# An encoder layer on eight cores: order of the second tile's first steps and of the last tile's gates, and a place for each state

## What was changed

In the second tile's norm, the squares of each half wait until x times g of the same four k is written; its first projection is split, so that each of the 8 matmuls waits for its own k alone; and two more projection groups of the first tile run before the statistics matmul. The two states have a place each in SBUF. In the last tile, all sums of squares but the last are added by VectorE instead of VectorE or GpSimd, and one k more is added there, so that TensorE sums two buffers instead of three; the embedding groups of d = 0 and 1 are put ahead of the gates of d = 3 and 4, and the others two steps ahead of their use; the final sums are spread differently over the steps; the stores go out one k at a time, in an order of their own, instead of in five pieces.

```diff
--- before.py
+++ after.py
@@ -443,11 +443,12 @@
         c.hcv = piece("hcv", 4, n + 2)
         c.acc = piece("acc", 2, n)
         c.dT = piece("dT", 4, n, 2)
+        so_o = so_at[tag]
         c.so = vf32(so_o, 68).rearrange("p (c n) -> p c n", c=4); pg.place(("so", tag), so_o, 272)
         return c
 
     CP_o = r.p
-    so_o = ARENA_BYTES - 320
+    so_at = {"p": ARENA_BYTES - 320, "s": ARENA_BYTES - 640}
     CP = make_ctx("p", TM)
     CS = make_ctx("s", NSAMP)
 
@@ -547,6 +548,8 @@
         def pre(self):
 
             t, n = self.t, self.n
+
+            then = [("H", HA[t], k) for k in range(KD)] if t == 1 and self.full else None
             self.rt, self.rk = self.slot()
             self.src, self.sk = self.rt, self.rk
             adders = "pool" if self.full else ("pool", "dve")
@@ -554,9 +557,12 @@
             xv = X[t] if self.full or t else X[0][:, :, NHALO:TW0]
             for h in range(2):
                 base, keys = 4 * h * TM, [("sq", 0, 2 * h), ("sq", 0, 2 * h + 1)]
-                pg.op("act", lambda e, h=h, base=base: e.activation(out=SQA[:, base:base + 4 * n].rearrange("p (k n) -> p k n", k=4),
-                                                                    in_=xv[:, 4 * h:4 * h + 4, :], func=AF.Square),
-                      c_act(4 * n), reads=[("x", t, 4 * h + i) for i in range(4)], writes=keys)
+                def square(e, h=h, base=base):
+                    out, src = SQA[:, base:base + 4 * n].rearrange("p (k n) -> p k n", k=4), xv[:, 4 * h:4 * h + 4, :]
+                    if e is nc.vector:
+                        return e.tensor_tensor(out=out, in0=src, in1=src, op=ALU.mult)
+                    return e.activation(out=out, in_=src, func=AF.Square)
+                pg.op("act", square, c_act(4 * n), reads=[("x", t, 4 * h + i) for i in range(4)] + (then[4 * h:4 * h + 4] if then else []), writes=keys)
                 for m in (2 * n, n):
                     pg.op(adders, lambda e, m=m, base=base: e.tensor_tensor(out=SQA[:, base:base + m], in0=SQA[:, base:base + m],
                                                                             in1=SQA[:, base + m:base + 2 * m], op=ALU.add),
@@ -574,8 +580,8 @@
             n = self.n
             self.square(k, ("act", "pool"))
             if 1 <= k <= top:
-                pg.op(("dve", "pool"), lambda e: e.tensor_tensor(out=self.at(0), in0=self.at(0), in1=self.at(k), op=ALU.add),
-                      (c_dves(n), c_pool(n)), reads=[("sqk", 0), ("sqk", k)], writes=[("sqk", 0)])
+                pg.op("dve", lambda e: e.tensor_tensor(out=self.at(0), in0=self.at(0), in1=self.at(k), op=ALU.add),
+                      c_dves(n), reads=[("sqk", 0), ("sqk", k)], writes=[("sqk", 0)])
 
         def known(self, b):
             ri = self.rk[1]
@@ -647,11 +653,10 @@
                     pg.op("dve", lambda e, k=k: e.scalar_tensor_tensor(out=xs(t, k), in0=xs(t, k), scalar=gcol[:, g, k:k + 1],
                                                                        in1=PS[b][:, 0:n], op0=ALU.mult, op1=ALU.mult),
                           c_dve(n), reads=[("x", t, k), ("ps", b), ("cst",)], writes=[("x", t, k)])
-            for ks in ((0, 1), (2, 3), (4, 5), (6,), (7,)):
-                lo, hi = ks[0], ks[-1] + 1
-                pg.dma("sp", lambda e, lo=lo, hi=hi: e.dma_start(
-                    out=yt[t][:, lo * n:hi * n].rearrange("p (k n) -> p k n", k=hi - lo), in_=X[t][:, lo:hi, :]), (hi - lo) * n / 2.0,
-                    reads=[("x", t, k) for k in ks], store=True)
+
+            for k in (0, 2, 1, 4, 6, 3, 7, 5):
+                pg.dma("sp", lambda e, k=k: e.dma_start(out=yt[t][:, k * n:(k + 1) * n], in_=X[t][:, k, :]), n / 2.0,
+                       reads=[("x", t, k)], store=True)
 
         def y(self, shared=()):
 
@@ -897,7 +902,7 @@
         held = []
         for i in range(lo, hi):
             kind, c = ZORDER[i]
-            b = zmm(t, kind, c, split=(t == 0 and i == 0))
+            b = zmm(t, kind, c, split=(t < 2 and i == 0))
             held.append((kind, c, b))
             kept.add(b)
         return held
@@ -957,8 +962,9 @@
     N1[1].xg()
     N1[1].pre()
     held = zhold(1, 0, 2)
+    zrun(0, 10, 12)
     N1[1].S()
-    zrun(0, 10, 14)
+    zrun(0, 12, 14)
     zflush(1, held)
     zrun(0, 14, 16)
     zrun(1, 2, 16)
@@ -1094,37 +1100,49 @@
     for d in range(KD):
         dgroup([prev[0]], 4, d)
         N.xg((d,))
-        N.chunk(d, 5)
+        N.chunk(d, 6)
         if d >= 2:
             part(d - 2)
     sb = nextbank()
     kept.add(sb)
     part(6)
     N.onesum(sb, 0, True, False)
-    N.onesum(sb, 6, False, False)
+    N.onesum(sb, 7, False, True)
     part(7)
-    N.onesum(sb, 7, False, True)
     N.known(sb)
-    kept.discard(sb)
+
+    def embed(d):
+
+        b = cple(4, d)
+        kept.add(b)
+        pled.append(b)
+
     def hold4(d):
         b = nextbank()
         kept.add(b)
         held.append(cgate(4, d, range(KD), b))
-    for d in range(G, 6):
-        hold4(d)
+    pled = []
+    for d in range(2):
+        embed(d)
+        hold4(G + d)
+    kept.discard(sb)
     N, sb = NL[4], None
     for d in range(KD):
-        cev(4, d, (cple(4, d), held[d]), inps=d >= 6, load=N.load if d == 7 else None)
+        if d + 2 < KD and d != 5:
+            embed(d + 2)
+        cev(4, d, (pled[d], held[d]), inps=d >= 6, load=N.load if d == 7 else None)
         kept.discard(held[d])
-        if d < 2:
-            hold4(6 + d)
-        N.square(d, ("act", "pool") if d < 4 else ("act",) if d < 6 else ("pool",) if d == 6 else ("dve",))
-        if d == 4:
+        kept.discard(pled[d])
+        if d + 5 < KD:
+            hold4(d + 5)
+        if d == 5:
+            embed(7)
             sb = nextbank()
             kept.add(sb)
-        if d >= 4:
-            N.onesum(sb, d - 4, d == 4, False)
-    for k in range(4, KD):
+        N.square(d, ("act", "pool") if d < 5 else ("act",) if d < 6 else ("pool",) if d == 6 else ("dve",))
+        if d >= 5:
+            N.onesum(sb, d - 5, d == 5, False)
+    for k in range(3, KD):
         N.onesum(sb, k, False, k == 7)
     N.finish(sb, (1, 3, 5))
```

## What the kernel has to compute

```python
def _rms(x, g):
    x32 = x.astype(jnp.float32)
    y = x32 * lax.rsqrt(jnp.mean(x32 * x32, axis=-1, keepdims=True) + EPS) * g.astype(jnp.float32)
    return y.astype(x.dtype)
...
    h = _rms(x, g_mix)
    z = h @ w_in                                                        # (B, L, IN_COLS)
    ...
    a, new_conv = _conv_mix(bg, cg, v, conv_hist, w_conv)
    b, new_pool = _pool_mix(u, pool_hist, start, w_pool, pool_scale)
    x = x + jnp.concatenate([a, b], axis=-1) @ w_out
    f = jax.nn.relu(_rms(x, g_mlp) @ w_up)
    x = x + (f * f) @ w_down
    x = x + (p @ w_ple) * jax.nn.sigmoid(_rms(x, g_ple) @ w_ple_gate)
    return x, new_conv, new_pool
```

## The kernel as it stood

| what | before |
|---|---|
| time, median of 3 runs | 757.51 us (756.08 to 758.86) |
| the profiled execution: its time, the span of its slowest core (core 1) | 758.38 us, 756.8 us |
| spans of the eight cores | 751.8 to 756.8 us |
| granted TensorE clock of the eight cores | 0.989 to 0.993 |
| busy, core 1: PE, DVE, ACT, POOL | 727.7, 502.1, 317.7, 222.5 us |
| granted clock, 33.7 to 37.3 us, 37.3 to 40, 40 to 42, 42 to 44.5, 44.5 to 47 | 0.54, 0.98, 0.70, 0.56, 1.00 |
| chain of waits, whole span | PE 90%, DMA 6%, the rest 4% |
| last tile: wait of PE for the sum of squares, at 727.49 us | 0.80 us |
| last stores: five, issued by SP | from 749.99 us, 3.52 us |

### Profiler output for the unedited kernel

One profiled execution on the slowest core, in us unless ns is written; L12 is line 12 of the kernel. 1 busy time (PEld: TensorE's weight loads), 2 busy tenths in 40 slices (PEclk: granted clock), 3 DMA queues, 4 the chain that ended last, 5 costly groups with the idle time before them and its releaser, 6 DMA issues.

```text
span 756.8 us, 12655 instructions; the slowest of 8 cores (751.8 to 756.8 us)
## 1 busy us (share of the span) xinstructions
PE 727.7 (96%) x4022; PEld 400.4 (53%) x4022; DVE 502.1 (66%) x870; ACT 317.7 (42%) x536; POOL 222.5 (29%) x242
## 2 busy tenths in 40 slices
PE   4889999999899999999999999999999999999994
PEld 2345555555455555555555555555555555555552
DVE  3578677887465666566566576666766766677644
ACT  3446526443672112112212236734534634845364
POOL 3437342751020000000000020223823643361644
PEclk9999999999999999999999999999999999999998
DMA  9996000025429334443233333333574893387502
GB/s 168 212 182 220 22 1 2 1 38 98 93 36 165 72 56 70 79 76 58 56 56 58 56 60 73 72 77 56 136 134 77 139 215 63 56 171 154 147 1 91
DMA packets 13825, 68.04 MB, mean 90 GB/s; under 512 B 1728, under 2 KB 3904, under 8 KB 8512
## 3 DMA queue, kind: packets, MB, share of 16 engines
q0 software_dynamic: 8064, 49.96, 37.9%
q1 hardware_dynamic: 5696, 17.27, 6.6%
HBM read 108.59 MB, written 8.59 MB: 155 GB/s over the span
## 4 chain that ended last, share of the span: by engine, by line
PE 90%; DMA 6%; issue 1%; ACT 1%; DVE 1%; POOL 1%; POOLq 0%; SPq 0%; DVEq 0%; ACTq 0%
PE ps L811 29%; PE ps L799 29%; PE ps L686 13%; PE ps L773 7%; PE ps L828 7%; DMA arena<-xt 3%; PE ps L821 2%; PE ps L613 1%; DMA arena<-w_in 1%; DMA st_p<-arena 1%; PE ps L600 1%; PE ps L760 0%; ACT arena L514 0%; POOL arena L577 0%; POOL arena L644 0%
## 5 line engine op out<-in xcount | busy, mean ns | idle before, releaser
L767 DVE TENSOR_TENSOR arena<-arena,ps 128x416 f32<-128x416 f32 x360 | 210.0, 586 | 45.4 <-PE ps L773 11.2
L811 PE MATMUL ps<-arena 128*128 128x416 bf16 x1280 | 236.3, 339 | 0.0
L799 PE MATMUL ps<-arena 128*128 128x416 bf16 x1280 | 233.4, 341 | 2.0 <-DVE arena L802 2.0
L799 PEld LDWEIGHTS ps<-arena 128*128 128x128 bf16 x1280 | 125.6, 98 | 105.2 <-issue 7.7
L804 ACT ACTIVATE arena<-arena 128x416 bf16<-128x416 f32 x160 | 86.5, 547 | 223.4 <-DVE arena L802 223.0
L811 PEld LDWEIGHTS ps<-arena 128*128 128x128 bf16 x1280 | 125.2, 98 | 100.5 <-issue 1.2
L802 DVE SCALAR_TENSOR_TENSOR arena<-ps,arena 128x416 f32<-128x416 f32 x160 | 94.1, 590 | 104.8 <-PE ps L799 93.7
L686 PE MATMUL ps<-arena 128*128 128x416 bf16 (+1 forms) x640 | 125.4, 347 | 6.5 <-DMA arena<-w_in 3.8
L686 PEld LDWEIGHTS ps<-arena 128*128 128x128 bf16 x640 | 63.3, 99 | 62.0 <-issue 14.1
L561 POOL TENSOR_TENSOR arena<-arena 128x416 f32<-128x416 f32 (+1 forms) x47 | 67.0, 1434 | 92.4 <-DVE arena L561 58.9
L514 ACT ACTIVATE arena<-arena 128x416 bf16<-128x416 f32 (+1 forms) x120 | 71.1, 635 | 15.7 <-PE ps L811 5.7
(11 more groups left out here) (76 smaller groups left out, 445.4 us busy)
## 6 DMA issues: line engine op xcount, KB each, us to landing
arena<-w_up POOLq DMA_DIRECT2D x19, 1024.0 KB, 9.3
arena<-w_down POOLq DMA_DIRECT2D x19, 1024.0 KB, 8.9
yt<-arena SPq DMA_DIRECT2D x19, 416.0 KB, 5.8
arena<-xt SPq DMA_DIRECT2D x8, 832.0 KB, 8.3
arena<-w_in POOLq DMA_DIRECT2D x8, 512.0 KB, 19.8
arena<-w_out POOLq DMA_DIRECT2D x2, 1024.0 KB, 42.0
arena<-w_gate POOLq DMA_DIRECT2D x1, 2048.0 KB, 18.0
arena<-xt SPq DMA_DIRECT2D x4, 432.0 KB, 7.4
```

What stands on the lines that cost most here:

```text
L767: pg.op("dve", lambda e: e.tensor_tensor(out=xs(t, d), in0=xs(t, d), in1=PS[b][:, 0:TS[t]], op=ALU.add), c_dve(TS[t]), reads=[("ps", b), ( ...
L799: pg.op("pe", [lambda e, k=k: e.matmul(PS[b][:, 0:TS[t]], lhsT=UPB[j % 2][:, k, c * 128:(c + 1) * 128], rhs=hs(t, k), start=(k == 0), stop ...
L811: pg.op("pe", [lambda e, i=i, j=j, w=w, k=k: e.matmul(PS[b][:, 0:TS[t]], lhsT=DNB[j % 2][:, k, d * 128:(d + 1) * 128], rhs=FT[w % NFT][:, ...
```

## On the chip

About level: a run takes 0.47% less time than it did.

The changed kernel takes 753.82 us (median of 6 runs, 753.66 to 754.69) against 756.6 us for the kernel before in its 6 runs: a ratio of 0.9953, with an interval of 0.9938 to 0.9969. By the medians it is faster by 2.8 us, by the ratio by some 3.5 us (2.3 to 4.7), and the time lies 0.8 us above the range that was given.

What follows compares the result with a forecast made beforehand. TensorE, busy 727.7 of 756.8 us, was taken as the bound. Gains of 2.9, 3.7 and 2.5 us sum to 9.1, off 757.5: 748.4; allowing for new waits, 749.5 us, range 746.0 to 753.0.

Steps and rivals of the forecast that it cites:

- The second tile: Second tile's start: x times g first and a split projection remove TensorE's 2.69 us wait; two groups ahead, 2.9 us gained.
- GpSimd's sums near 44.2, where the statistics matmul stood already: Second tile's norm: Square ends near 40.0 us, GpSimd's sums near 44.2; two projection groups moved ahead fill the time.
- The states: State stores: a place each removes VectorE's 6.60 us wait, TensorE's 2.05 us loss and about 1.7 us of slow matmuls: 3.7 us.
- The last tile: Last tile: earlier sum of squares, embedding matmuls in front and finer stores together gain 2.5 us.
- the sum of squares comes about 1 us sooner: Last tile: without GpSimd's adds the sum of squares comes about 1 us sooner.
- with them in front the chain starts earlier: Last tile: embedding matmuls run at 734.41 us; put in front, GpSimd's chain of 1.04 us additions, ending at 743.56, starts earlier.
- The finer stores: Last tile's end: finer stores counted within the 2.5 us in all; the prediction gives them no size of their own.
- The way to slower that was named: Missing gate banks, add-backs delayed by VectorE's sums, and a statistics matmul wait dropping the clock: 760 us; slower given 0.04.
- The lack of a bank for the last gates: Last tile, part of the way to slower: held embedding banks leave the last gates without a bank.

## Afterwards

### Why the prediction was wrong

The forecast was a faster kernel, 749.5 us; it is faster, at 753.8. The main cause of the measured outcome is two gains off TensorE's waits, of 1.9 us (a place for each state, run alone: ratio 0.9975) and 1.4 us (the last tile's part alone: 0.9982), beside a third change that brought nothing (the second tile's part alone: 0.9997).

**The second tile, forecast 2.9 us, measured none.** With x times g ahead of the Square, TensorE was to come two projection groups further before the statistics matmul, the one that sums this tile's squares, and that matmul was to stay where it was. The step that failed is "GpSimd's sums near 44.2, where the statistics matmul stood already". Counted from the landing of the second half of the tile's x that is 8.2 us; the matmul stood at 10.0 us. The sum had taken the Square and GpSimd's three additions back to back. In the trace of the changed kernel the Square ends 0.4 us later than that, because ScalarE puts another operation of 0.59 us ahead of it, and from its end to the end of the sums it takes 5.5 us instead of 4.2. On five cores, the slowest among them, GpSimd's queue holds another small operation between the additions, which waits 1.0 us for VectorE; VectorE had taken 2.33 us for an instruction whose median in that execution is 0.58 us, during GpSimd's addition of 1.94 us. On the other three cores the addition itself takes 2.4 us, and the sums take 5.1 to 5.3 us.

The price could be read before the change. In the trace of the kernel before, on core 1, the Square ends at 37.71 us and the sums 6.15 us later, at 43.86, with the same wait of 1.00 us in GpSimd's queue:

```profile
37.86 1.94 POOL L561 TENSOR_TENSOR arena<-arena 128x832 f32<-128x832 f32 x1 [0.90 <-ACT arena L557]
...
40.57 1.06 POOL L561 TENSOR_TENSOR arena<-arena 128x416 f32<-128x416 f32 x1
42.63 0.22 POOL L730 TENSOR_TENSOR arena<-arena 128x16 bf16<-128x16 f32 x1 [1.00 <-DVE arena L753]
42.80 1.06 POOL L564 TENSOR_TENSOR arena<-arena 128x416 f32<-128x416 f32 x1
```

From the forecast end of the Square, 40.0 us, these 6.15 us lead to 46.1 us, 10.1 us after x; on the five cores the sums ended 9.9 us after x.

So TensorE does the two groups that were moved ahead and then stands 2.56 us on the slowest core. Where the clock drops behind this wait (0.63 and 0.69 in the next 5 us of that core), the first tile ends 18.5 us after x, against 18.07 us before; the five cores whose clock stays up gain about 1.3 us. That the sums' lateness gave the gain back is shown by a kernel that puts the statistics matmul two more groups later: the matmul again stands 10.0 us after x, the wait is gone, the tile ends 14.8 us after x, and the kernel takes 0.9914 of the time of before. With it the whole change brings 6.5 us, of the 8.0 that were forecast.

The Trainium skill ("SBUF — State Buffer", section "SBUF: two separate sides") says that GpSimd and VectorE share a pair of ports as an exclusive lock, which the one that starts first holds for a whole instruction, and which VectorE needs, among other cases, when it reads two inputs from SBUF. The trace agrees: VectorE's slow instruction reads two SBUF inputs, starts 0.06 us after GpSimd's addition starts and ends 0.45 us after it ends. The traces also hold the one without the other. In the changed kernel this VectorE instruction runs 128 times on 128x416 elements over the eight cores. In 64 of them no long GpSimd addition overlaps it, and it takes 0.58 to 0.60 us. In 61 it starts behind an addition of 0.9 us or more and ends 0.45 us after that addition's end, however early it started. In the last three, at this place on cores 0, 1 and 2, the two start within 0.02 us of each other; then VectorE takes 0.58 us and the addition 2.4 us instead of 1.94, as on core 0:

```profile
38.40 0.58 DVE L728 SCALAR_TENSOR_TENSOR arena<-arena 128x416 bf16<-128x416 f32 x1
38.42 2.37 POOL L567 TENSOR_TENSOR arena<-arena 128x832 f32<-128x832 f32 x1
```

**The states, forecast 3.7 us, measured 1.9.** The sum had TensorE's wait for the first state's store, 2.05 us, and its slow matmuls behind it, 1.7 us. The mechanism was right: with the place alone changed, the wait for the store disappears on every core, and the stretch (64 matmuls of the first up-projections) takes 11.83 us on all eight. The term was mis-sized. It was read from the slowest core, where the clock dropped to 0.72 behind the wait and the stretch took 15.7 us. The other seven needed 12.3 to 13.5 us; their gain is 0.4 to 1.7 us. When the slowest core loses its extra, the next one sets the time, and that one was only 1.4 us shorter (755.4 against 756.8 us).

**The last tile, forecast 2.5 us, measured 1.1 in the changed kernel's stretches and 1.4 in the time with this part alone.** One number held: the sum of squares comes about 1 us sooner. From the start of the last down-projections to ScalarE's root of that sum it takes 12.65 us instead of 13.62. But the reason given, that GpSimd's adds go, was not the cause, so the size came out by luck: with VectorE's added sums the first ones matmul (one of those that sum the squares over the partitions) comes 0.25 us later, not sooner. The gain is that one pair of ones matmuls is saved, 0.7 us, and that three gate matmuls, 0.5 us, now run behind the last pair and not ahead of it.

The step that failed is "with them in front the chain starts earlier", as a gain of its own: with the embedding matmuls in front of the gates, GpSimd's chain of additions was taken as the limit. It did move forward, and the last squares with it. But TensorE has 79 matmuls to do between the first ones matmul and the last, and in the changed kernel it does them without a wait, so the 17.6 us are its work. Of the 1.65 us gained there, 0.7 us is the saved pair, and the rest is closed gaps. The last squares are done about 740.3 us, and the final root starts at 743.15, when TensorE has got to the end of its ones matmuls. Leaving out three of the eight pairs of ones matmuls shortened the stretch by 1.15 us, and then TensorE waited for the squares.

The finer stores, a part of those 2.5 us, brought nothing: with five stores put back the end stays 10.39 us after the last ones matmul. The span ends when GpSimd's closing instruction is done, 8.0 us after its last multiplications begin, and the last store has landed by then.

The 0.3 us by which the end lies later in the changed kernel than before (10.39 against 10.10 us) is ScalarE starting its root that much later behind the last ones matmul. With the last tile's part alone it isn't there; its cause stays open.

The way to slower that was named was in part seen: a new wait at the statistics matmul did drop the clock again, and cost the gain of the second tile. The lack of a bank for the last gates was not seen: TensorE runs through them without a wait.

### What to carry to other kernels

When work is moved ahead of a wait, follow what the wait was for along every engine that feeds it, and put in the small operations that stand between in those queues: a reorder that starts one consumer earlier delays another. The trace of before often holds the length of such a chain, with its waits in it; a sum of the bare operations is shorter. Size a wait by all cores, not by the slowest one, whose extra is gained only down to the next core. Where an engine's own work fills a stretch without a gap, count that work before moving anything else forward in it.

### What the runs showed of the hardware

A wait of about the same length lowers TensorE's clock on one core and not on another. In the changed kernel the wait at the statistics matmul is 2.6 us on core 3 and 2.9 us on core 4. Busy time and granted clock around it, core 3 first, then core 4:

```profile
44.40:47.00 2.60, 0.05 (x1) 0.08 (x1) 1.59 (x3) 0.20 (x1) 2.26 (x3) 1.00 1.00 165
47.00:49.50 2.50, 2.50 (x7) 1.08 (x8) 0.04 (x1) 1.20 (x3) 0.00 (x0) 0.63 1.04 177
49.50:52.00 2.50, 2.50 (x11) 1.13 (x10) 1.55 (x3) 0.81 (x2) 0.88 (x1) 0.69 1.02 170
```

```profile
41.20:44.10 2.90, 0.07 (x1) 0.10 (x1) 1.78 (x4) 0.20 (x1) 2.30 (x3) 1.00 1.07 180
44.10:46.00 1.90, 1.90 (x9) 0.98 (x10) 0.00 (x0) 0.84 (x2) 0.00 (x0) 1.00 1.01 164
```

Core 3 falls to the lower level, 1.2 GHz, for part of the stretch behind it, and core 4 stays at 2.4 GHz after the longer wait. The same order of work stands in four of the kernels, and in their traces 18 of 32 cores fell (three of eight in the changed kernel, six with the other parts undone). The wait cost a core 0 or about 1.7 us more (16.8 against 18.5 us after x), and the slowest core of each of the four is one that paid.

GpSimd's closing instruction takes 7.72 to 7.73 us on every core of every run looked at. It is issued as the first of its last three multiplications starts, and these fill the first 3.1 us of it. It sets the end of the span, 8.0 us after that start, in all of the kernels but the one with the states' places alone. There the last store landed later than in the others, 7.7 to 7.9 us after that start, and on four cores the end came 0.3 us after the landing, up to 0.2 us later than elsewhere.
